# A large fp32 kernel: the softmax attention's stages shifted by one head, one panel split moved up, and identity products in the norms' waits

## The diff under test

Four things. (1) In the first mixer's attention, TensorE weighs head u-1 after turning head u, VectorE keeps the output of head u-1 where it kept that of u; the scores and the turned probabilities of a head now share three banks (two of the four pieces share one), the outputs have banks 6 and 7, and `pt` has two slots. (2) In each round of the recurrence ScalarE does `split(p + 3)`, the second panel of the next round, after the gelus, ahead of the sigmoids; it did it at the start of the next round. (3) TensorE runs products of the identity with itself into an unused bank in norms n1 to n6: 16 at the start, 14 ahead of each tile's first transpose after the first and 20 ahead of the last tile's, 8 at the end. (4) The first products of a gated ffn are done for panel 0 alone while `hlo` comes, and for panel 1 after them; and two modulation panels of a unit are dealt one to each half rather than both to the first.

```diff
@@ -385,7 +385,7 @@
             qf = sb("qf", [4, L], F32, s2)
             kf = sb("kf", [4, L], F32, s2)
             pr = sb("pr", [2, 4, L], F32, s2)
-            pt = sb("pt", [4, L], F32, s2)
+            pt = sb("pt", [2, 4, L], F32, s2)
             qm = sb("qm", [2, L], F32, s2)
             bias = sb("bias", [2, 2 * P], F32, s2)
         with ExitStack() as s2:
...
@@ -472,6 +472,9 @@
     ROWS = lambda st, tag: Rows(tag, TOKENS[st])
     LAST_UNIT = {(st, tag): len(ROWS(st, tag).units) - 1 for st in LAYER for tag in "dg"}
 
+    SCORE_ORDER, TURN_ORDER = (2, 0, 1, 3), (1, 3, 0, 2)
+    head_bank = lambda u, w: (3 * (u % 2) + (1, 2, 1, 0)[w - 1], 3 * P if w == 1 else 0)
+
     ROW_COL = lambda r, j: 72 + 8 * (r % 2) + j
 
 
...
@@ -492,6 +495,7 @@
     group_of = lambda t: 0 if t < L // P else 1
     JUNK_BANK = {"n0": 4, "n4": 4}
 
+    halves_of = lambda n: (range(0, (n + 1) // 2), range((n + 1) // 2, n))
     macc_ring = lambda k: 3 if k < NM1 else 4
     LAST_BANKS = [2, 6, 4, 0]
     FIRST_MODS = [mraw[:, 0, :], mraw[:, 1, :]] + [y_whole[:, PANEL * n:PANEL * (n + 1)] for n in range(3)] + [mod5[:, :], mraw[:, 0, :], mraw[:, 1, :]]
@@ -672,7 +676,7 @@
             def units(c, p, i=None, mods=(0, 0)):
 
                 for n in range(2):
-                    for v in (range(2, mods[1]) if n else range(min(2, mods[1]))):
+                    for v in halves_of(mods[1])[n]:
                         mod_load(mods[0] + v, i, 2 * m.half)
                     if m.gated or n == 0:
                         split(p + n + 1, i, m.per_trip)
...
@@ -767,6 +771,7 @@
                     if r >= 1:
                         act.wait_ge(*at("rec", (r - 1, n)))
                     act.activation(gy[:, n, :], ps[:, 2 + n, :], ACT.Gelu_apprx_tanh).then_inc(*up("gelu", (r, n)))
+                split(p + 3)
                 for n in range(2):
                     j = 2 * r + n
                     act.wait_ge(*at("gates", (r, n)))
...
@@ -809,11 +814,12 @@
                                    accum_out=small[:, 40 + 4 * (u % 2) + i:41 + 4 * (u % 2) + i]).then_inc(*up("exp", (u, i)))
 
             def keep_transposed(u):
-                for j in range(4):
+                for j in TURN_ORDER:
                     act.wait_ge(*at("tr", (u, j)))
-                    if u >= 1:
-                        act.wait_ge(*at("pv", u - 1))
-                    act.activation(pt[:, j, j * P:L], ps[:, 4 * (u % 2) + j, j * P:L], ACT.Copy).then_inc(*up("pt", (u, j)))
+                    if u >= 2:
+                        act.wait_ge(*at("pv", u - 2))
+                    b, c = head_bank(u, 4 - j)
+                    act.activation(pt[:, u % 2, j, j * P:L], ps[:, b, c:c + L - j * P], ACT.Copy).then_inc(*up("pt", (u, j)))
 
             load_bias(0)
             load_bias(1)
...
@@ -1319,15 +1325,15 @@
                 for i in range(4):
                     dve.wait_ge(*at("scores", (u, i)))
                     if u >= 2:
-                        dve.wait_ge(*at("tr", (u - 2, 3)))
+                        dve.wait_ge(*at("tr", (u - 2, TURN_ORDER[-1])))
                     near = max(0, i - 1) * P
...
@@ -1346,7 +1352,7 @@
 
                 o, t = 64 * (u % 2), u // 2
                 dve.wait_ge(*at("pv", u))
-                src = ps[o:o + 64, 4 * (u % 2), :].rearrange("p (a n) -> p a n", a=2)
+                src = ps[o:o + 64, 6 + u % 2, :].rearrange("p (a n) -> p a n", a=2)
                 hi, lo = hhi[o:o + 64, 2 * t:2 * t + 2, L:TT], hlo[o:o + 64, 2 * t:2 * t + 2, L:TT]
                 chain(dve.tensor_copy(hi, src))
                 dve.tensor_tensor(lo, src, hi.bitcast(F32), ALU.subtract).then_inc(*up("att", u))
...
@@ -1359,10 +1365,12 @@
             for u in range(HEADS):
                 if u + 2 < HEADS:
                     one_head(u + 2)
-                keep(u)
+                if u >= 1:
+                    keep(u - 1)
                 if u + 2 < HEADS:
                     biased_max(u + 2)
                     normalise(u + 2)
+            keep(HEADS - 1)
             for k in range(KD):
                 dve.wait_ge(*at("bhi", ("rec", k)))
                 dve.tensor_tensor(blo[:, k, :], y[:, k, 0:L], bhi[:, k, :].bitcast(F32), ALU.subtract).then_inc(*up("blo", ("rec", k)))
...
@@ -1674,6 +1682,11 @@
                                     start=(j == 0), stop=(j == KD - 1))
             ins.then_inc(*up(f"first_read{k % 2}", k))
 
+        def keep_warm(n, bank=3):
+
+            for _ in range(n):
+                pe.matmul(ps[:, bank, 0:P], const("ident"), const("ident"), start=True, stop=True)
+
         def turn_h(st, k):
 
             T = NORMS[st][1][0]
@@ -1687,6 +1700,8 @@
                 pe.wait_ge(*at("y", (st, NORMS[st][0][0] // P - 1)))
             for t in TILES(T):
                 if k == 0:
+                    if NORMS[st][0] and t:
+                        keep_warm(20 if t == T // P - 1 else 14)
                     pe.wait_ge(*at("xn", (st, t)))
                 c = bank * 512 + t * P
                 ins = pe.transpose(ps[:, c // 512, c % 512:c % 512 + P], yt[:, t, k * P:(k + 1) * P], const("ident"))
@@ -1706,8 +1721,18 @@
         def norm(st):
             post, pre = NORMS[st]
             if pre:
+                if st == "n4":
+                    pe.wait_ge(*at("y", (st, 0)))
+                elif st in ("n2", "n6"):
+                    pe.wait_ge(*at("y", (st, 3, "first")))
+                elif post:
+                    pe.wait_ge(*at("gate_rows", st))
+                if post:
+                    keep_warm(16, 6 if st == "n4" else 3)
                 for k in range(len(turn_banks(st))):
                     turn_h(st, k)
+                if post:
+                    keep_warm(8)
             else:
                 for t in TILES(L):
                     pe.wait_ge(*at("x_new", (st, t)))
@@ -1735,10 +1760,10 @@
 
             def first_ups():
 
-                pe.wait_ge(lo_ready, m.p0 + m.UP)
+                pe.wait_ge(lo_ready, m.p0 + 1)
                 for k in range(KD):
                     pe.wait_ge(*at("h_lo", (pre, k)))
-                    for n in range(2):
+                    for n in range(1 if m.gated else 2):
                         for h in range(2 if m.gated else H):
                             ins = up_product(m.p0, n, h, k)
                         if k == KD - 1:
@@ -1747,6 +1772,12 @@
                             else:
                                 ins.then_inc(*up("up_first"))
                     turn_more(pre, k)
+                if m.gated:
+                    pe.wait_ge(lo_ready, m.p0 + 2)
+                    for h in range(2):
+                        for k in range(KD):
+                            ins = up_product(m.p0, 1, h, k)
+                    ins.then_inc(panel_used, 1)
 
             def ups(c, p, i=None):
                 for n in range(2):
@@ -1908,38 +1939,47 @@
             def scores(u):
                 pe.wait_ge(*at("qm", u))
                 pe.wait_ge(*at("k", u // 2))
-                for i in range(4):
-                    b = 4 * (u % 2) + i
-                    claim([b], ("biased", (u, i)))
-                    pe.matmul(ps[:, b, 0:(i + 1) * P], qm[:, u % 2, i * P:(i + 1) * P], kf[:, u // 2, 0:(i + 1) * P],
-                              start=True, stop=True).then_inc(*up("scores", (u, i)))
+                for i in SCORE_ORDER:
+                    b, c = head_bank(u, i + 1)
+                    if i:
+                        claim([b], ("biased", (u, i)))
+                    ins = pe.matmul(ps[:, b, c:c + (i + 1) * P], qm[:, u % 2, i * P:(i + 1) * P], kf[:, u // 2, 0:(i + 1) * P],
+                                    start=True, stop=True)
+                    if i != 2:
+                        ins.then_inc(*up("scores", (u, i)))
+                C.name("scores", (u, 2), *C.labels[("scores", (u, 0))])
 
             def turn(u):
                 pe.wait_ge(*at("probs", (u, 3)))
-                for j in range(4):
-                    b = 4 * (u % 2) + j
-                    claim([b], ("pt", (u, j)))
+                for j in TURN_ORDER:
+                    b, c = head_bank(u, 4 - j)
+                    if j != 3:
+                        claim([b], ("pt", (u, 3 if j == 1 else j)))
                     for i in range(j, 4):
-                        ins = pe.transpose(ps[:, b, i * P:(i + 1) * P], pr[:, u % 2, i, j * P:(j + 1) * P], const("ident"))
-                    ins.then_inc(*up("tr", (u, j)))
+                        ins = pe.transpose(ps[:, b, c + (i - j) * P:c + (i - j + 1) * P], pr[:, u % 2, i, j * P:(j + 1) * P], const("ident"))
+                    if j != 1:
+                        ins.then_inc(*up("tr", (u, j)))
+                C.name("tr", (u, 1), *C.labels[("tr", (u, 3))])
 
             def weigh(u):
 
-                b, t = 4 * (u % 2), u // 2
+                b, t = 6 + u % 2, u // 2
                 claim([b], ("att", u))
                 for j in range(4):
```

(14 more changed lines are left out.)

## The program it belongs to

```python
def sandwich(x, fn, g_pre, g_post, shift, scale, gate, res_w):
    h = modulate(rmsnorm(x, g_pre), shift, scale)
    y = rmsnorm(fn(h), g_post)
    return x + res_w * gate[:, None, :] * y

def mixer(h, ...):                       # first block
    q, k, v, xr, yr, g_att, g_rec = jnp.split(h @ w_in, idx, axis=-1)
    att = chunked_attention(q, k, v, rel_bias) @ w_att_o      # 8 heads of 64, band bias, softmax
    xr = causal_depthwise_conv(xr, conv_w, conv_b)
    rec = (rg_lru(xr, lru_wa, ...) * jax.nn.gelu(yr)) @ w_rec_o
    return (sigmoid(g_att) * att + sigmoid(g_rec) * rec) @ w_out

# the whole: ffn1, mixer, ffn2 (first block); mixer, MLP, mixer, MLP (second block)
```

## Baseline

| what | value |
|---|---|
| median of 3 runs | 4464.09 us (4456.55 to 4465.99) |
| profiled execution, its time / its span | 4472.22 us / 4470.3 us |
| PE busy | 3978.6 us (89%), 18628 matmuls |
| DVE / ACT / POOL busy | 2296.9 / 1369.7 / 1350.3 us |
| mean granted TensorE clock | 0.943 of full |
| first mixer: rounds of the recurrence, attention | about 480 to 615 us, 690 to 773 us |

### Its profile

One profiled execution on the slowest core, in us unless ns is written; L12 is line 12 of the kernel. 1 busy time (PEld: TensorE's weight loads), 2 busy tenths in 40 slices (PEclk: granted clock), 3 DMA queues, 4 the chain that ended last, 5 costly groups with the idle time before them and its releaser, 6 DMA issues.

```text
span 4470.3 us, 50814 instructions
## 1 busy us (share of the span) xinstructions
PE 3978.6 (89%) x18628; PEld 3190.3 (71%) x18628; DVE 2296.9 (51%) x3495; ACT 1369.7 (31%) x1832; POOL 1350.3 (30%) x1012
## 2 busy tenths in 40 slices
PE   7999787999997888889879979999887979788999
PEld 6888674877776846757758868888674847667887
DVE  4676735126665263452582257777536252834334
ACT  3222533242224242143122242111324243224223
POOL 1444330433443202102232322332220303444443
PEclk8999898999998999999989989999998989999999
DMA  4454210223332101101111123333110201122222
GB/s 175 166 191 160 74 68 29 103 76 132 141 141 85 54 1 39 51 1 38 57 66 48 61 81 113 113 115 120 47 54 0 80 10 66 68 83 76 97 100 85
DMA packets 57219, 364.66 MB, mean 82 GB/s; under 512 B 5744, under 2 KB 12144, under 8 KB 13936
## 3 DMA queue, kind: packets, MB, share of 16 engines
q1 hardware_dynamic: 42064, 271.11, 17.2%
q10 hardware_dynamic: 15008, 91.49, 5.4%
HBM read 360.49 MB, written 2.10 MB: 81 GB/s over the span
## 4 chain that ended last, share of the span: by engine, by line
issue 66%; POOL 23%; PE 10%; DVE 0%; ACT 0%; POOLq 0%; DVEq 0%; ACTq 0%
POOL b_wlo L558 23%; PE ps L1640 3%; PE ps L1641 3%; PE ps L1642 3%; POOLq L572 0%; ACT ps L613 0%; DVE b_y L1151 0%; DVE b_x L1155 0%; PE ps L1692 0%; DVE b_y L1178 0%; PE ps L1703 0%; ACT b_whi L599 0%; POOLq L574 0%; DVE b_y L1204 0%; PE ps L1716 0%
## 5 line engine op out<-in xcount | busy, mean ns | idle before, releaser
L558 POOL TENSOR_TENSOR b_wlo<-b_raw,b_whi 128x512 fp32r<-128x512 f32 x1008 | 1350.1, 1370 | 3099.6 <-ACT b_whi L599 3099.6
L1640 PE MATMUL ps<-b_hhi,b_whi 128*128 128x512 f32 (+1 forms) x3160 | 1185.4, 375 | 110.2 <-POOL b_wlo L558 45.0
L1641 PE MATMUL ps<-b_hlo,b_whi 128*128 128x512 f32 (+1 forms) x3160 | 1169.0, 370 | 0.0
L1642 PE MATMUL ps<-b_hhi,b_wlo 128*128 128x512 f32 (+1 forms) x3160 | 1167.3, 369 | 0.0
L1640 PEld LDWEIGHTS ps<-b_hhi,b_whi 128*128 128x128 f32 x3160 | 607.1, 192 | 220.6 <-issue 65.5
L599 ACT ACTIVATE b_whi<-b_raw 128x2048 fp32r<-128x2048 f32 x252 | 480.7, 1907 | 743.4 <-PE ps L1642 731.4
L1641 PEld LDWEIGHTS ps<-b_hlo,b_whi 128*128 128x128 f32 x3160 | 607.3, 192 | 98.8 <-issue 1.9
L1642 PEld LDWEIGHTS ps<-b_hhi,b_wlo 128*128 128x128 f32 x3160 | 605.4, 192 | 100.3
L1099 DVE SCALAR_TENSOR_TENSOR b_macc<-b_mraw,b_csil,b_macc 128x256 f32<-128x256 f32 x868 | 508.9, 642 | 7.0
L1204 DVE TENSOR_TENSOR b_y<-ps,b_y 128x512 f32<-128x512 f32 x496 | 335.5, 689 | 263.1 <-PE ps L1642 263.0
L1640 PE MATMUL ps<-b_whi,b_dhi 128*128 128x512 f32 x992 | 397.9, 401 | 41.5 <-DVE b_y L1204 23.6
(11 more groups left out here) (277 smaller groups left out, 4770.8 us busy)
## 6 DMA issues: line engine op xcount, KB each, us to landing
b_raw<-panels SPq DMA_DIRECT2D x252, 1024.0 KB, 4.8
b_mraw<-mod_panels ACTq DMA_DIRECT2D x78, 1024.0 KB, 6.6
b_y<-mod_panels ACTq DMA_DIRECT2D x3, 1024.0 KB, 15.9
b_xin<-xT SPq DMA_DIRECT2D x1, 2048.0 KB, 25.5
b_mraw<-mod_panels SPq DMA_DIRECT2D x2, 1024.0 KB, 18.9
b_rope<-rope ACTq DMA_DIRECT2D x4, 512.0 KB, 3.8
outT<-b_xout SPq DMA_DIRECT2D x4, 512.0 KB, 3.8
b_mod<-mod_panels ACTq DMA_DIRECT2D x1, 1024.0 KB, 20.9
```

The lines of the kernel that those rows point to most:

```text
L558: ins = pool.tensor_tensor(wlo[:, s, c], raw[:, s, c], whi[:, s, c].bitcast(F32), ALU.subtract)
L1640: pe.matmul(out, a[0], b[0], start=first, stop=False)
L1641: pe.matmul(out, a[0], b[1], start=False, stop=False)
L1642: return pe.matmul(out, a[1], b[0], start=False, stop=last)
```

## Timing with the edit

New time over old: 1.0074, so slower.

The changed kernel took 4494.31 us (median of 5 runs, 4488.68 to 4503.12) against 4464.09 us: ratio 1.0074, interval 1.0061 to 1.0087. It is 30 us slower, where 4416 us was forecast.

The account below looks back on a forecast made before the run. PE is busy for 89% of the span, so only shortening its waits, or the slow clock behind them, counts. Recurrence 28, attention 18 and the rest 2 sum to 48 us off 4464: 4416 us, between 4396 and 4438.

Parts of the forecast that it names:

- the dealing of the modulation panels: In the units' modulation panels: together with the order of the ffn's first products, perhaps 1 us gained.
- The identity products: In the norms: they remove no wait and can only keep the clock; about even, 0 to 3 us gained.
- A product's length: In the norms: 16 small products took 1.95 us at full clock, so 20 products take 2.4 us.
- Their number in the wide norms n3 to n5: In n3, whose last two tiles are early, 34 products stand bare, 4 us; the last wait is 1.19 us.
- the step that the clock is worth about 1 us in the first products: In each norm: the kept clock wins about 1 us in the first products, besides 1.5 us in transposes.
- The prediction's own way to a loss: Clock drops anyway, identity products cost 40 us over six norms, earlier split only moves the wait: about 4475 us; slower 0.02.
- The attention: In the first mixer: a head's period falls from 11.8 to about 9.3 us; with a wait at the start, 18 us gained.
- The earlier split in the recurrence: In rounds 1 to 3 and first q panels: 24.5 us of GpSimd waits and some 4 us slow clock go, 28 us.
- The ffn's first products: In the ffn: their new order, together with the dealing of modulation panels, gives perhaps 1 us.

## Afterwards

### Why the prediction was wrong

A gain of 48 us was forecast, to 4416 us, and a loss of 30 us was measured.

**The main cause, which the prediction had priced at a gain of about 1 us: the dealing of the modulation panels.** A modulation panel holds weights for the later norms; a unit is one pass of a sublayer's loop, done in two halves. Where a unit has two such panels, the change gives one to each half, on VectorE, which multiplies them, and on ScalarE, which issues their loads. The prediction gave no working for this term and put nothing for a wait. ScalarE runs in order, so the second load now goes out behind the first half's activation. VectorE has its data 5.1 us after the issue and stands still 3.5 us for it, in 15 units of the first MLP (51.1 us of waits where there were 3.3). VectorE and TensorE wait for each other in this loop (TensorE 63.8 us for VectorE's adds, VectorE 112.8 us for TensorE's products), so a wait of one delays the other. The loop's period went from 35.9 to 41.0 us and the MLP's stage from 673.0 to 749.9 us, 8 us of which are its norm. With the loads alone issued early again, and all else as changed, the kernel took 4410.4 us instead of 4494.3. So the late load costs 83.9 us and is what turned the change from a gain into a loss. By the stages it costs 68.1 us in the first MLP and 20.7 us in the second ffn (470.1 against 449.4 us). The new dealing alone in the kernel before cost 73.5 us. The rival, that a panel's work on VectorE between the halves holds up the second half, fell: with that order kept and the loads early, the MLP took 681.8 us, against 680.7 us with the old order. The step that failed is this term: it did not ask when the load is issued. The Trainium skill ("DMA: Bandwidth & Descriptors", anatomy of one DMA) fits a transfer, there for GpSimd's path, as about 2 us plus the bytes at 436 GB/s; an estimate by it for 1 MB is 4.4 us, and the trace's 5.1 us is of that size, somewhat above it.

The wait of 3.5 us makes the period 5.1 us longer. The rest is read off TensorE's longer wait: it stands 4.25 us for VectorE's add, the granted clock is 0.70 in the 5 us around it, and the next product takes 0.79 us where the usual one takes 0.39; VectorE's fourth add then waits 1.92 us where it waited 0.64, which is 1.3 of the 1.6 us left. That this is the clock's doing was read from the trace and not tried by itself.

**The identity products, priced at 0 to 3 us of gain, cost 27.4 us.** They were to fill TensorE's waits in the norms and keep its clock up. Without them the changed kernel took 4466.9 us. Two terms were mis-sized.
- A product's length: a row that read `x16` and 1.95 us was taken for 16 products. A product of two fp32 operands makes two rows, so it was eight, and a product takes 0.235 us at full clock, twice the figure used. 14 take 3.3 us and 20 take 4.6 us, where the last tile was at hand within 1.2 us. In n3 the prediction took 34 products as bare, at 4 us; they are 8.0 us at 0.235 us each. The Trainium skill ("FP8 and Floating Point Precision", TensorE precision notes) has a true fp32 product as four passes through the array; 128 columns at 2.4 GHz are 0.053 us, so four passes are 0.213 us by this estimate, and the trace agrees, with two rows of 0.117 us, 0.235 us together.
- Their number in the wide norms n3 to n5: they stand ahead of five of the six tiles, and but for one tile of n3 the prediction put the 14 ahead of a middle tile at nothing. In n4 VectorE had the last tile ready at 2541.2 us and TensorE came to it at 2551.5 us, behind its own identity products. From the products before a norm to the first after it the time grew by 3.2 us in n1, 3.9 in n2 and n6, 8.8 in n3, 10.0 in n4 and 7.3 in n5: 37.1 us.

With the 16 at the start and the 8 at the end kept and only those ahead of tiles left out, it took 4468.9 us, so nearly all of the cost was theirs.

The clock did hold: 1.00 through n1, where it had been 0.50 to 0.58, and 1.00 in the other five norms too. What that gives back is small. From the first product after a norm to the norm's last transposes, which stand among these products, n1 took 7.6 us instead of 8.8, n4 18.7 instead of 20.3, n6 7.6 instead of 8.6. Against the changed kernel without the identity products the six norms give back 1.3, 0.7, 2.8, 1.6, 2.2 and 0.5 us over this stretch, 9.1 us in all. The 37.1 us less these 9.1 are 28.0, and 27.4 were measured. So the step that the clock is worth about 1 us in the first products was near for n1, n2, n4 and n6, and low for n3 and n5. The Trainium skill ("TensorE: Matmul & The Clock Gate", part 1) says that the array falls to 1.2 GHz when idle and that activity releases it; the trace agrees, with 0.50 in n1 without the products and 1.00 with them.

The prediction's own way to a loss was another: the clock drops in spite of the products, and the earlier split gains nothing. Neither happened. Its sum does not come out either: 40 us of cost against the attention's 18 us of gain is 4486 us, and not 4475.

**The attention was right.** Weighing head u-1 after turning head u was to bring the period from 11.8 to 9.3 us and save 18 us. The period is 9.3 us, and from the first scores to the last product with v it takes 76.9 us instead of 96.3: 19.4 us.

**The earlier split in the recurrence was right and under-sized.** 28 us were forecast, 24.5 of them waits for GpSimd and some 4 for the slow clock behind them. Those waits are gone, and from the first product after n1 to the first scores it takes 169.7 us instead of 205.8: 36.1 us. The term that was too small is the clock's. TensorE was busy for 181.3 us of this stretch at a mean granted clock of 0.93, and is busy for 169.7 us at 1.00, 11.6 us less. About 1 us of it is the identity products': without them, and with the old dealing, the stretch takes 170.8 us. The later sigmoids cost nothing that shows.

**The ffn's first products were under-sized.** Together with the dealing they were to give about 1 us. The first ffn had one wait of 8.0 us for GpSimd; in the kernel before with the new dealing alone it is still 8.0 us, in the changed kernel with the old dealing it is 3.9, and with the new order and the new dealing it is gone. The stage is 11.4 us shorter; some 3 us more come from the clock, which rose earlier in this profiled execution (first product of the ffn at 57.5 us instead of 60.6) and did so or not in runs with the same code there. No run did this part alone.

With the old dealing and without identity products, the kernel took 4410.5 us, 54 us less than the 4464.6 us of the kernel before beside it; a gain of 47 us was forecast for these parts. The two costs, 57.1 us for the dealing and 27.4 us for the identity products, each found by undoing one part, give 4409.8 us for this kernel. The prediction held for the parts that had a wait in the profile to remove, and failed on the two that add or move work without one.

### What to carry to other kernels

When work is dealt out anew over a loop, follow each piece's load as well as its computation: on an engine that runs in order, the place of the load's issue sets how early the data can come. Keep the issue early and move only the work; here that was 4410.4 against 4494.3 us. Filler products to hold TensorE's clock go only where the wait is longer than they are, sized in rows that were counted against the code, and what they can win is read first: here 0.5 to 2.8 us a norm, against 3 to 10 us of cost.

### What the runs showed of the hardware

- The granted clock held at 1.00 through each of the six norms with identity products ahead of every tile but the first. In the kernel with products only at a norm's start and end it was 0.74 and then 0.50 in the middle of n1, and the kernel took nearly the same time as with none (4468.9 and 4466.9 us). Windows over n1 of the run with the ends only (us, engines' busy time, clock, DMA share, GB/s):

```profile
445.00:450.00 5.00, 3.80 (x33) 3.46 (x31) 4.89 (x9) 3.44 (x10) 0.00 (x0) 1.00 0.00 0
450.00:455.00 5.00, 0.33 (x1) 0.14 (x1) 4.93 (x6) 3.07 (x4) 3.19 (x2) 0.74 0.00 0
455.00:460.00 5.00, 1.93 (x8) 1.64 (x9) 3.42 (x5) 2.33 (x5) 4.61 (x3) 0.50 0.00 0
```

The same norm in the changed kernel:

```profile
450.00:455.00 5.00, 3.44 (x31) 3.25 (x31) 4.89 (x7) 1.85 (x5) 5.00 (x3) 1.00 0.00 0
```

- A matmul of two fp32 operands of 128 columns is two rows of 0.117 us at full clock: 14 identity products are 28 rows and take 3.29 us. A transpose against the same identity is one row.
- A load of 1 MB from ScalarE's queue was ready for VectorE 5.1 us after its issue in one unit of the first MLP; over the 28 loads of 2560 to 3190 us the profile's median from issue to landing is 4.9 us.
